# A two-block transformer kernel on eight cores: other order of the first loads and of the work ahead of the first projection

### What is the reference?

```python
h = jnp.concatenate([meta, x], axis=1)                       # 16 + 256 tokens
hn = rms_norm(h, ln_pre_mix[layer])
proj = jnp.einsum('bld,dc->blc', hn, w_in[layer])            # q_a k_a v_a q_b k_b v_b f
f_b = proj[..., OFF_VB:] + b_forget[layer]                   # 8 columns: the forget gate
o_a = swa_sink_attention(q_a, k_a, v_a, sinks[layer], rel_bias)   # T5 bias from rel_bias
o_b = forgetting_attention(q_b, k_b, v_b, f_b)               # cumsum(log_sigmoid(f_b))
mix = jnp.concatenate([o_a.reshape(B, L, SWA_Q_W), o_b.reshape(B, L, FOX_W)], axis=-1)
h = h + rms_norm(jnp.einsum('blc,cd->bld', mix, w_out[layer]), ln_post_mix[layer])
...
# second block: six vectors of 1024 shift, scale and gate its two halves
mod = silu(c) @ w_ada + b_ada
```

### What was edited?

x's first quarter goes ahead of weight tile 0 on the weights' queue. The condition is loaded into all 128 partitions by one broadcast DMA after x has landed, and silu is taken on all of them; its spread by TensorE and its copies by VectorE are gone. The bias sum moves behind tile 0 on TensorE, and behind x's low part on VectorE. The forget gate's eight matmuls write four groups of 32 partitions of the bank, two chunks a group, with weights padded to 32 columns; VectorE multiplies all groups by rstd, and one more matmul with stacked identities adds them up after tile 3. ScalarE's forget steps come at tile 4 instead of tile 1. The first two w_ada tiles are asked for after the bias line's store is asked for, and the DVE works off its modulation tiles somewhat later (fewer in the projection, one more between the fox tables).

```diff
--- before.py
+++ after.py
@@ -330,7 +330,7 @@
         f_work = put("f_work", [P, 6, N1], x_at)
         squares_at = top[0]
         squares = put("squares", [P, DC, N1])
-        w_f_sb = put("w_f_sb", [P, DC, HEADS])
+        w_f_sb = put("w_f_sb", [P, DC + 1, OWN])
         bf_sb = put("bf_sb", [P, 1])
         rel_sb = put("rel_sb", [P, HEADS])
         cum_q = put("cum_q", [P, 2, HEADS])
@@ -426,7 +426,7 @@
             bias_tables_landed squared norm_summed rstd_set
             high_set low_set tile_used x_high_set x_low_set proj_evacuated v_turned rows_landed
             forget_done forget_set forget_exp cum_set cum_turned cum_spread fox_tables_set
-            cond_row_set cond_spread cond_set ada_used scores_done scores_read max_set exp_done probs_set probs_turned probs_t_set
+            cond_set forget_parts_set ada_used scores_done scores_read max_set exp_done probs_set probs_turned probs_t_set
             attended mixed_set silu_set ffn_act_set ffn_high_set ffn_low_set
             own_h_set rot_done v2_turned v2_set own_q_set rope_set k_rope_set own_squared latent_set
             outputs_done out_squared out_mean_set out_gained out_rstd_set rows_added rest_squared rows_rstd_set diag_set turned own_picked own_resid_copied
@@ -533,9 +533,10 @@
         @block.sync
         def _(sp):
 
-            sp.dma_start(ring[:, 0, :], weights[0]).then_inc(landed[0], 16)
             for q in range(4):
                 sp.dma_start(x_in[:, 2 * q:2 * q + 2, :], x_t[:, 2 * q:2 * q + 2, :]).then_inc(x_landed[q], 16)
+                if q == 0:
+                    sp.dma_start(ring[:, 0, :], weights[0]).then_inc(landed[0], 16)
             for t in range(1, RING):
                 sp.dma_start(ring[:, t, :], weights[t]).then_inc(landed[t], 16)
             sp.dma_start(consts1[:, 0:FEW_ROWS], const1[:, 0:FEW_ROWS]).then_inc(s["consts_landed"], 16)
@@ -557,14 +558,14 @@
             nc.gpsimd.memset(eps[:, :], EPS).then_inc(s["ones_set"], 1)
             pool.dma_start(rel_sb[0:BUCKETS, :], rel).then_inc(s["bias_in_landed"], 16)
             pool.dma_start(line_consts[0:BUCKETS, :], const1[0:BUCKETS, LINE_COLS:]).then_inc(s["bias_in_landed"], 16)
-            pool.dma_start(cond[0:1, :], cond_row).then_inc(s["cond_landed"], 16)
             pool.dma_start(w_f_sb, w_f).then_inc(s["first_landed"], 16)
             pool.dma_start(consts1[0:HEADS, FEW_ROWS:], const1[0:HEADS, FEW_ROWS:LINE_COLS]).then_inc(s["first_landed"], 16)
             pool.dma_start(bf_sb[0:HEADS, :], b_f).then_inc(s["first_landed"], 16)
+            for q in range(4):
+                pool.wait_ge(x_landed[q], 16)
+            pool.dma_start(cond[:, :], cond_row.broadcast_to([P, D])).then_inc(s["cond_landed"], 16)
             pool.wait_ge(s["bias_vec_set"], 2)
             pool.dma_start(bias_line, bias_vec[0:HEADS, :]).then_inc(s["bias_stored"], 16)
-            for q in range(4):
-                pool.wait_ge(x_landed[q], 16)
             for j in range(2):
                 pool.dma_start(ada_slots[:, j, :], w_ada[j]).then_inc(ada_landed[j], 16)
             pool.wait_ge(s["bias_stored"], 16)
@@ -625,8 +626,6 @@
                 nc.scalar.preload_act_table_set("natural_log_exp_and_others")
 
             act.dma_start(vec[:, :], vectors).then_inc(s["vec_landed"], 16)
-            act.wait_ge(s["cond_landed"], 16)
-            nc.scalar.activation(cond[0:1, :], cond[0:1, :], ACT.Silu).then_inc(s["cond_row_set"], 1)
             log_exp_tables()
 
             def square(dst, src):
@@ -675,6 +674,9 @@
                     high_to(2 + q // 2)
                 square(squares[:, 2 * q:2 * q + 2, :], x_in[:, 2 * q:2 * q + 2, :])
             high_to(4)
+            act.wait_ge(s["cond_landed"], 16)
+            nc.scalar.activation(cond[:, :], cond[:, :], ACT.Silu).then_inc(s["cond_set"], 1)
+            log_exp_tables()
             factors((rstd, bank[7][:, 0:N1], N1, D))
 
 
@@ -689,7 +691,7 @@
 
             for j in range(N_QK1):
                 high_to(T_QK1 + j + 1 + LEAD)
-                if j == 1:
+                if j == 4:
 
                     act.wait_ge(s["forget_set"], 1)
                     step(nc.scalar.activation(f_work[0:HEADS, 1, :], f_work[0:HEADS, 0, :], ACT.Abs))
@@ -970,26 +972,30 @@
 
             pe.wait_ge(s["ones_set"], 1)
             stay_warm(bank[0], 5)
-            pe.wait_ge(s["bias_in_landed"], 16 * 2)
-            hot = cst1("bucket", BUCKETS)
-            nc.tensor.matmul(bank[4][0:HEADS, 0:512], rel_sb[0:BUCKETS, :], hot[:, 0:512], start=True, stop=True)
-            nc.tensor.matmul(bank[5][0:HEADS, 0:N_BIAS - 512], rel_sb[0:BUCKETS, :], hot[:, 512:N_BIAS],
-                             start=True, stop=True).then_inc(s["bias_summed"], 1)
-            pe.wait_ge(s["cond_row_set"], 1)
-            for half in range(2):
-                ins = nc.tensor.matmul(bank[2 + half][:, :], ones[0:1, :], cond[0:1, 512 * half:512 * (half + 1)], start=True, stop=True)
-            ins.then_inc(s["cond_spread"], 1)
-            pe.wait_ge(s["cond_set"], 2)
+            def sum_bias():
+
+                pe.wait_ge(s["bias_in_landed"], 16 * 2)
+                hot = cst1("bucket", BUCKETS)
+                nc.tensor.matmul(bank[4][0:HEADS, 0:512], rel_sb[0:BUCKETS, :], hot[:, 0:512], start=True, stop=True)
+                nc.tensor.matmul(bank[5][0:HEADS, 0:N_BIAS - 512], rel_sb[0:BUCKETS, :], hot[:, 512:N_BIAS],
+                                 start=True, stop=True).then_inc(s["bias_summed"], 1)
+
             for j in range(N_QK1):
                 linear(R_QK1 + j, T_QK1 + j, qk1_cols(j), X_QK1 if j == 0 else None)
+                if j == 0:
+                    sum_bias()
                 if j == 1:
                     for q in range(4):
                         sum_paired(q, N1)
                     squared[0] += 4
                     pe.wait_ge(s["forget_weights_set"], 1)
                     for c in range(DC):
-                        ins = nc.tensor.matmul(bank[6][0:HEADS, 0:N1], w_f_sb[:, c, :], x_in[:, c, :], start=(c == 0), stop=(c == DC - 1))
+                        rows = slice(c % GROUPS * OWN, (c % GROUPS + 1) * OWN)
+                        ins = nc.tensor.matmul(bank[6][rows, 0:N1], w_f_sb[:, c, :], x_in[:, c, :], start=(c < GROUPS), stop=(c >= DC - GROUPS))
                     ins.then_inc(s["forget_done"], 1)
+                if j == 3:
+                    pe.wait_ge(s["forget_parts_set"], 1)
+                    nc.tensor.matmul(bank[6][0:HEADS, 0:N1], w_f_sb[:, DC, 0:HEADS], f_work[:, 3, :], start=True, stop=True).then_inc(s["forget_done"], 1)
 
             def spread(h):
 
@@ -1382,7 +1388,7 @@
 
                 for j in range(next_ada[0], min(next_ada[0] + n, N_ADA)):
                     if j == 0:
-                        dve.wait_ge(s["cond_set"], 2)
+                        dve.wait_ge(s["cond_set"], 1)
                     later = j - ADA_LATER
                     if j < ADA_LATER:
                         dve.wait_ge(ada_landed[j % 2], 16 * (j // 2 + 1))
@@ -1393,14 +1399,6 @@
                 next_ada[0] = min(next_ada[0] + n, N_ADA)
 
 
-            dve.wait_ge(s["bias_summed"], 1)
-            m = cst1("bmask", HEADS)
-            nc.vector.tensor_tensor(bias_vec[0:HEADS, 0:512], bank[4][0:HEADS, :], m[:, 0:512], ALU.add).then_inc(s["bias_vec_set"], 1)
-            nc.vector.tensor_tensor(bias_vec[0:HEADS, 512:N_BIAS], bank[5][0:HEADS, 0:N_BIAS - 512], m[:, 512:N_BIAS],
-                                    ALU.add).then_inc(s["bias_vec_set"], 1)
-            dve.wait_ge(s["cond_spread"], 1)
-            for half in range(2):
-                nc.vector.tensor_copy(cond[:, 512 * half:512 * (half + 1)], bank[2 + half][:, :]).then_inc(s["cond_set"], 1)
             low_to(1)
             dve.wait_ge(s["vec_landed"], 16)
             for q in range(4):
@@ -1409,13 +1407,19 @@
                     ins = nc.vector.scalar_tensor_tensor(out=x_low[:, c, :], in0=x_in[:, c, :], scalar=vcols("pre_mix")[:, c:c + 1],
                                                          in1=x_high[:, c, :].bitcast(F32), op0=ALU.mult, op1=ALU.subtract)
                 ins.then_inc(s["x_low_set"], 1)
+            low_to(2)
+            dve.wait_ge(s["bias_summed"], 1)
+            m = cst1("bmask", HEADS)
+            nc.vector.tensor_tensor(bias_vec[0:HEADS, 0:512], bank[4][0:HEADS, :], m[:, 0:512], ALU.add).then_inc(s["bias_vec_set"], 1)
+            nc.vector.tensor_tensor(bias_vec[0:HEADS, 512:N_BIAS], bank[5][0:HEADS, 0:N_BIAS - 512], m[:, 512:N_BIAS],
+                                    ALU.add).then_inc(s["bias_vec_set"], 1)
             for q in range(4):
-                if q % 2 == 0:
-                    low_to(2 + q // 2)
+                if q == 2:
+                    low_to(3)
                 dve.wait_ge(s["squared"], q + 1)
                 nc.vector.tensor_tensor(squares[:, 2 * q, :], squares[:, 2 * q, :], squares[:, 2 * q + 1, :], ALU.add).then_inc(s["squares_added"], 1)
```

(19 more changed lines are left out.)

### What did one profiled run look like?

One profiled execution on the slowest core, in us unless ns is written; L12 is line 12 of the kernel. 1 busy time (PEld: TensorE's weight loads), 2 busy tenths in 40 slices (PEclk: granted clock), 3 DMA queues, 4 the chain that ended last, 5 costly groups with the idle time before them and its releaser, 6 DMA issues.

```text
span 539.3 us, 7635 instructions; the slowest of 8 cores (534.0 to 539.3 us)
## 1 busy us (share of the span) xinstructions
PE 432.8 (80%) x2990; PEld 342.4 (63%) x2990; DVE 336.3 (62%) x701; ACT 198.6 (37%) x393; POOL 78.0 (14%) x115
## 2 busy tenths in 40 slices
PE   6799998899999999999999999997988402222335
PEld 2579986667799999999999998786634200000002
DVE  0777778772779787877878755743533993443442
ACT  1853226974574435344353443643412110000001
POOL 2400110000301111101110000400000633333100
PEclk9699999999999999999999999998988655656656
DMA  8999979000999999999997554699431699999970
GB/s 215 341 225 307 323 227 325 12 2 15 275 320 337 347 302 350 336 328 327 331 306 248 191 167 140 204 315 344 161 110 47 205 330 345 341 343 339 346 241 10
DMA packets 32883, 134.51 MB, mean 249 GB/s; under 512 B 3952, under 2 KB 4336, under 8 KB 28496
## 3 DMA queue, kind: packets, MB, share of 16 engines
q0 software_dynamic: 14704, 71.63, 40.8%
q1 hardware_dynamic: 18000, 62.35, 35.5%
q10 hardware_dynamic: 144, 0.06, 0.1%
HBM read 133.87 MB, written 0.16 MB: 249 GB/s over the span
## 4 chain that ended last, share of the span: by engine, by line
PE 68%; DMA 16%; DVE 6%; ACT 4%; issue 3%; POOL 2%; POOLq 0%; DVEq 0%; ACTq 0%
PE psum L1091 15%; PE psum L962 12%; PE psum L964 11%; PE psum L963 11%; DMA front_rows<-experts,expert 7%; DMA back_rows<-experts,expert 5%; PE psum L1176 3%; PE psum L1344 3%; DMA line_consts<-const 2%; PE psum L1063 2%; DMA ring<-weights 2%; PE psum L1049 2%; PE psum L1182 1%; PE psum L1122 1%; POOL front_rows L608 1%
## 5 line engine op out<-in xcount | busy, mean ns | idle before, releaser
L962 PE MATMUL psum<-x_high,w_high 128*128 128x256 f32 (+1 forms) x528 | 151.9, 288 | 6.4 <-DVE x_low L1409 3.4
L964 PE MATMUL psum<-x_high,ring_low 128*128 128x256 f32 (+1 forms) x528 | 150.0, 284 | 0.0
L963 PE MATMUL psum<-x_low,w_high 128*128 128x256 f32 (+1 forms) x528 | 149.7, 284 | 0.0
L1372 DVE TENSOR_TENSOR ring_low<-ring,w_high 128x1024 fp32r<-128x1024 f32 x96 | 116.6, 1220 | 15.8 <-ACT w_high L656 15.8
L962 PEld LDWEIGHTS psum<-x_high,w_high 128*128 128x128 f32 x528 | 100.6, 191 | 11.7 <-issue 10.2
L656 ACT ACTIVATE w_high<-ring 128x1024 fp32r<-128x1024 f32 x96 | 98.4, 1052 | 19.3 <-DMA ring<-weights 13.8
L963 PEld LDWEIGHTS psum<-x_low,w_high 128*128 128x128 f32 x528 | 100.8, 191 | 1.0 <-issue 0.2
L964 PEld LDWEIGHTS psum<-x_high,ring_low 128*128 128x128 f32 x528 | 100.7, 191 | 0.0
L1344 PE MATMUL psum<-front_rows,weighted 128*32 128x512 f32 x80 | 20.7, 1010 | 50.4 <-DVE weighted L1860 50.4
L795 ACT ACTIVATE silu_sb<-psum 128x256 f32<-128x256 f32 x22 | 8.5, 387 | 98.2 <-PE psum L964 98.2
L1344 PEld LDWEIGHTS psum<-front_rows,weighted 128*32 128x32 f32 x80 | 3.9, 159 | 63.3 <-DVE weighted L1860 56.5
(11 more groups left out here) (282 smaller groups left out, 619.2 us busy)
## 6 DMA issues: line engine op xcount, KB each, us to landing
ring<-weights SPq DMA_DIRECT2D x110, 512.0 KB, 10.8
ada_later<-w_ada POOLq DMA_DIRECT2D x36, 512.0 KB, 9.5
ada_slots<-w_ada POOLq DMA_DIRECT2D x12, 512.0 KB, 9.1
late<-weights POOLq DMA_DIRECT2D x12, 512.0 KB, 14.1
ring<-weights_q SPq DMA_DIRECT2D x8, 384.0 KB, 3.0
bias<-bias_line POOLq DMA_DIRECT2D x3, 512.0 KB, 11.9
small_sb<-small POOLq DMA_DIRECT2D x1, 1536.0 KB, 15.4
x_in<-x_t SPq DMA_DIRECT2D x4, 272.0 KB, 9.7
```

The source lines that it names most:

```text
L962: nc.tensor.matmul(b[:, 0:n], cut_cols(high, c), xh, start=(c == 0), stop=False)
L963: nc.tensor.matmul(b[:, 0:n], cut_cols(high, c), xl, start=False, stop=False)
L964: ins = nc.tensor.matmul(b[:, 0:n], cut_cols(low, c), xh, start=False, stop=(c == DC - 1))
L1372: nc.vector.tensor_tensor(ring_low[:, u % RING, :], ring[:, u % RING, :], w_high[:, n % HIGHS, :].bitcast(F32), ALU.subtract).then_inc(s[" ...
```

### What were the times without the change?

| what | us |
|---|---|
| time, median of 3 runs | 544.71 (543.18 to 559.82) |
| profiled execution | 542.01 |
| its span, slowest core | 539.3 |
| TensorE busy in the span | 432.8 (80%) |
| VectorE busy | 336.3 (62%) |
| ScalarE busy | 198.6 (37%) |

### What did the forecast say?

From tile 2 of the first projection on, TensorE was taken as the bound. 11 us gained there, part given back, left about 8 us at tile 4; 544.7 less 8.5 gave 536.2 us, range 531.5 to 541.5.

### Faster or slower?

The kernel needs nearly the same time, 0.49% more.

The changed kernel takes 546.7 us, the median (546.0 to 547.6), against 544.2 for the kernel before: a ratio of 1.0049 with a 95% interval of 1.0028 to 1.007, so about 0.5% slower. (Executions in which the cores of one die showed a lower clock, 559 to 566 us, are left out.) The profiled execution took 546.63 us with a span of 544.8 us; the slowest core is now core 0.

The account below looks back on a forecast made before the run.

Parts of the forecast that it names:

- about 11 us gained up to tile 2 of the first projection: First projection: with the bias and condition waits gone from before tile 0, tile 2 starts 11 us sooner.
- 3 given back at tile 4: First projection, tile 4: TensorE stands from 29 to about 32 us, leaving about 8 us gained.
- The first projection matmul: Kernel start: x's first quarter and tile 0 there at about 8.5 us, first matmul at about 11.5, before at 21.03.
- The condition's landing: Before the norm's factors: the 512 KB condition, asked for at 13.9 us, lands about 9.5 us later.
- The forget gate in four column groups: First projection, before tile 2: the forget gate takes 1.2 us instead of 3.78.
- A start of tile 4: First projection: tile 4 starts at about 32 us instead of 40.09.
- Tile 2 was to start at 23 us: First projection: tile 2 starts near 23 us instead of 33.84, 11 us gained.
- to stand 3 us for the norm's factors: Before tile 4: TensorE waits from 29 to about 32 us for condition, silu and two table loads on ScalarE.
- The gain at tile 4: First projection: tile 4 starts at about 32 us instead of 40.09, about 8 us gained.
- The sum then took off 8.5 us: Whole kernel: 544.7 us less 8.5 gives 536.2 us.
- from tile 2 on TensorE is the bound: From tile 2 of the first projection through the feed-forward stage: TensorE stays full, so an earlier start should carry through.
- strongest way to the slow side: Condition lands ten or more us later, holding factors and projection; late modulations delay attention: 547 us, no chance of its own.

### Why was the prediction wrong: the early start was real and was lost at the modulation tiles?

The prediction said 536.2 us (531.5 to 541.5): about 11 us gained up to tile 2 of the first projection, 3 given back at tile 4, and the rest carried to the end. The time was 546.7 us, 0.5% slower than before.

**The main cause.** VectorE makes the low part of each weight tile, and between two of them it takes a 512 KB tile of w_ada for the second block's modulation. It works in order. In the changed kernel it stands at the third such tile for 6 to 9 us (8.35 us on the slowest core, until 53.64 us), its lead of three low parts is used up, and TensorE waits 4 to 7 us for a low part on every core. The proof is in moving those tiles: with four instead of ten before attention, and nothing left out, the changed kernel took 539.0 us, 7.7 less, and TensorE waited at most 2.3 us for low parts on any core. The same edit in the kernel before took 544.1 us, no difference. So the cost is not the tiles as such, but that the early start runs into them.

**Why the tile lands late.** The bias sum was put behind tile 0 on TensorE, its mask behind x's low part on VectorE. So the bias line was stored later, and the five tables read back from it (about 1.7 MB) were asked for 6 us later, 27.6 instead of 21.5 us. The third w_ada tile stands behind them in the same queue: asked for 2.8 us earlier than before, it landed 8 us later (53.6 instead of 45.5). In every run that loads the tables, and on every core, it landed 1.7 to 5.3 us after the last of them. With the bias sum alone put back ahead of tile 0 the tables were asked for 2 us earlier, the tile landed at 46 to 51 us and the kernel took 542.6 us, though there tile 4 started 1.1 us sooner as well. With the tables not loaded at all it landed at 39 to 42 us, VectorE took it without a wait, and the kernel took 536.7 us; about 3 us of that arise behind the feed-forward part and are not explained. The broadcast condition was still there, so it is not what holds the tile. The Trainium skill, "DMA: Bandwidth & Descriptors", section "Two DMAs through the same engine are not ordered", says that within one queue of one DMA engine descriptors start in order. These runs agree: each change of when or whether the tables came moved the tile that stood behind them.

**Steps that held.** The first projection matmul was expected at 11.5 us and came at 10.6 us on average (10.1 to 11.2). The condition's landing was put at 9.5 us after its issue and took 8.3 to 10.6 (the row of w_ada tiles that the forecast leaned on has 10.4). The forget gate in four column groups was put at 1.2 us and took 1.12, against 3.78 before.

**A start of tile 4 that was right by luck.** It was put at 32 us, and the mean over the cores is 32.1 (29.8 to 35.05), against 38.5 before, but two errors cancel in it. Tile 2 was to start at 23 us. It did so, at 23.4 to 23.7, on four cores; on the other four, where the granted clock was at half until 22 to 26 us (core 0: 0.50 of full from 15 to 25 us), it started at 25.9 to 28.6. On average 7.3 us were gained up to there and not 11; the sum had no term for the clock. And TensorE was to stand 3 us for the norm's factors, behind the condition and two table loads. It stood for them on core 2 alone, 1.7 us:

```profile
31.15 0.62 PE L998 MATMUL psum<-f_work,w_f_sb 128*8 128x272 f32 x2 [1.72 <-DVE f_work L1441]
```

On the seven other cores tile 4 started 6.4 us after tile 2, and 5.8 us in the kernel before.

**A term that was mis-sized.** The gain at tile 4 was taken as 8 us, from the slowest core, with 40.09 us as the start of tile 4 before the change; that core's timeline has 39.55. Over all cores the gain is 6.4, since tile 4 of the kernel before starts at 36.8 to 40.4 us and that core is one of the late ones. The sum then took off 8.5 us, half a microsecond more than its steps give.

**The step that failed** is the first one: that from tile 2 on TensorE is the bound, so that an earlier start carries through. That was read from a stretch at 140 to 180 us. A full engine says that nothing else is later at the present start, and not by how much. The slack was to be read from the others: VectorE's list of waits before the change already had 6.7 us for w_ada tiles from 28 to 60 us, hidden behind its lead of three tiles, and on three cores TensorE already waited 0.4 to 1.0 us for a low part. An earlier TensorE by 6 us uses up that lead: by the start of tile 9 the lead of 6.4 us was a lag of 0.9, with 5.2 to 8.4 us of waits for low parts on each core. The forecast named late modulations in its strongest way to the slow side, with 547 us, which is the time that came, but tied it to a late condition, which did not happen, and left that time outside its range.

**Why slower and not even.** On core 0 the lead at tile 4 was 5.2 us, and the lag where the cumulated forget gates are turned, after the projection's last tile of q and k and the first of v, was 3.3: 8.5 us lost. TensorE's wait is 6.5 of it. The rest, about 2, is the clock: after the idle stretch from 49.7 us it fell to half, and the first matmuls of tile 9 started 0.23 us apart on the chain of waits, those after 60 us 0.13. On all cores the clock was at half for a part of that stretch (0.50 to 0.88 granted from 55 to 60 us), and from the start of tile 9 to the turn 17.2 us passed on average, against 15.2 in the kernel before and in the run with four early tiles. The Trainium skill, "TensorE: Matmul & The Clock Gate", section "Wait — 56ns, not 53.3ns?", puts back-to-back matmuls of a cold array N / 1.2 GHz apart, which makes 227 ns for the 272 columns here, by an estimate from it; the trace agrees with its 0.23 us.

**A second wait of the same kind.** With the same modulation tiles only taken at later steps, TensorE's wait at 50 us vanished and the gates were turned at 64.1 us on average instead of 71.4, but the kernel still took 543.4 us: VectorE then waited for later w_ada tiles between the tables that it makes for the forgetting attention, each asked for only when one of two slots was free. A stream paced in this way is a limit over the whole stretch, and shifting its places moves the wait.

**What stays open.** The run with four early tiles also moves 3 MB fewer before attention. For the wait at 50 us those bytes are not the cause: with the same ten tiles taken at later steps the third one landed as late (51.4 to 55.5 us), and that wait was gone. For the stretch behind it the waiting and the bytes are not separated; that ScalarE waited longer for weight tiles with four early tiles (11.9 us against 9.2) speaks against the bytes. Why the clock fell near the start on some cores and not on others is open too: on core 4, where it stayed full, TensorE waited 4.2 us for the low parts of x between 11 and 20 us, on core 5, where it fell, 0.5. Whether the tables hold the tile by their bytes or by their many short pieces was not tried.

### What carries over to other kernels?

When the front of a busy engine is to start earlier, look up for each engine that feeds it what it waited for just behind, and how many tiles of lead hid that: the gain ends where the lead does. Work that nobody needs soon, done in order on an engine that others depend on, must not wait on a transfer there; here it was worth 7.7 us to move it, but only once the front was early. And moving one small sum later can delay everything that stands behind its result in a DMA queue.

### What did the runs show of the hardware?

- Sixteen passes of the forget gate with 8 columns of weights in one column group took 3.78 us; with the eight chunks spread over four groups of 32 columns they took 1.12 us at full clock, a factor of 3.4.
- The condition broadcast to 128 partitions from one row of 4 KB landed 8.3 to 10.6 us after its issue, no slower than the first two 512 KB tiles of w_ada (8.6 to 13.4), asked for 5 to 9 us later.
- Cores of one execution differed by 5 us at tile 4 (29.8 to 35.05 us), mostly by how long the clock was at half before: from 15 to 20 us core 5 had 0.50 and cores 1, 3 and 4 had 1.00. With the same program up to there, other executions had other cores at half.
- After TensorE had stood 4 to 7 us for a low part, the clock was at half on every core for a while (core 0: 0.50 from 55 to 60 us), which cost 2.0 us on average up to the turn of the gates, besides the wait itself.
